# Scores with the cached keys two samples ahead of the turns, and page masks from one row of ones read at offsets

## The chip, the core and the metric

The kernel runs on one core of one Trainium2 chip. The metric is the device time of one execution in microseconds (us). The engines are TensorE (PE), VectorE (DVE), ScalarE (ACT) and GpSimd (POOL); SyncE (SP) issues loads. "PEld" in a profile is PE's loading of weights into its array, beside its products.

## What is computed

One layer of a decoder trunk for two groups with the same weights: a prompt of 256 rows and 8 samples of one row each, with 2048 cached keys and values per sample, in pages of 128 rows found through a page table. What bears on the change is the attention of the samples. A block is 256 cached rows, two pages; every head keeps the 3 blocks with the largest product of the query with the mean of their keys.

```python
def moba_attention(q, k, v, q_offset, slopes):
    ...
    k_mean = jnp.mean(kb.astype(jnp.float32), axis=2)
    ...
    gate = jnp.einsum('bshd,bnhd->bhsn', q.astype(jnp.float32), k_mean)
    gate = jnp.where(fully_past[None, None], gate, NEG)
    _, idx = lax.top_k(gate, ks)
    ...
        s_sel = jnp.einsum('bqhd,bhqnjd->bhqnj', q_c, k_sel)
        s_sel = jnp.where(ok_sel, s_sel - slopes[None, :, None, None, None] * dist_sel, NEG)
        ...
        scores = jnp.concatenate([s_sel.reshape(B, H, qc, ks * MOBA_BLOCK), s_own], axis=-1)
        p = jax.nn.softmax(scores, axis=-1)
```

Beside it stand a projection of the inputs (`w_in`) into queries, keys, values, two inputs of a gated convolution (a and b) and two sets of gates, a depthwise convolution over 31 taps, an output projection and a SwiGLU part.

## The kernel before

**Order.** The program is written by hand, one block for each engine. The engines run their own instructions in the written order and wait for each other by counting semaphores. No scheduler moves anything.

**Stages.** First come the modulation and the norm, then the tiles of queries, keys, values and of a0, b0 on PE (`split`, three products for each of 8 slices), up to about 110 us. Then comes a loop over `b` from 0 to 7, one turn for each sample and at the same time for each head of the prompt, up to about 304 us. Then follow the branches' projections, the output projection and the SwiGLU part, on PE nearly all the time.

**Keys.** A chunk is 8 pages of one sample, 128 partitions by 4096 words; sample b has the chunks 2b and 2b + 1, and "keys n" is chunk n. POOL issues the gathers (`gather_k`, `gather_v`, line 549), between its own work: before the loop between the remainders `rest` of the split weights (line 585, which need ACT's rounded copy `phi`), in the loop between the additions of the convolution's taps (line 574: 6, then 6, then 8 in a turn). Keys go round three places (`k_place`, two of `kring` and one of `wring`); a gather waits until `k_used` says that the chunk three before it has been read. Values of a sample go to `vring`, two chunks, once the sample before has been used.

**Scores.** DVE scores a sample in four steps. A step is `multiply` (line 1054: four pages of keys by the query, spread over the partitions by PE into bank `qbc`, line 1492) and `add_up` (line 1061, into `sall`). Before the loop stand the four steps of sample 0 and the first multiply of sample 1. In turn b the rest of sample b + 1 is spread between the small operations of the softmax; its multiply of step 0 stands at the turn's head.

**A turn.** PE sums the scores of the turn's sample over blocks (line 1628, needs `scored`), weighs the values of the sample before (line 1614, needs `p_ready` of that sample), and then takes the block sums copied by DVE (`gsT`, line 1157) to the gates (line 1639). DVE ranks the blocks and makes penalties (line 1187); PE spreads them to a mask (lines 1657 and 1659, with `inquad`: four squares of 128 columns, each with 32 columns of ones at its own place); DVE adds the mask (line 1196), takes the maximum (1199), which PE transposes (1668), and so on to `rinv` and the probabilities `pg` (`p_ready`, line 1233). In between PE runs tiles of the gates (line 1462), whose weights `mix0` to `mix6` come two turns ahead of their use at the earliest: a load waits for the last tile of the one two before. In turn 0 DVE also makes the samples' own scores (`own_scores`, lines 1086 to 1088), on which a product on PE (1644) and then ACT's copy of it (`sown`) wait.

The lines that set the distance:

```python
                def multiply_next(half):
                    if b + 1 < B:
                        multiply(b + 1, half)
                ...
                if b >= 1:
                    multiply_next(0)
                dve.wait_ge(gs_ready, b + 1)
                v.tensor_copy(gsT[:, :], sums_).then_inc(gst_ready, 1)
```

Of the kernel before, what the change touches and what calls it, by code (L numbers as in the profile page):

```python
# [5 lines left out]
F32 = mybir.dt.float32  # L6
F32R = mybir.dt.float32r
I32 = mybir.dt.int32
U32 = mybir.dt.uint32
ALU = mybir.AluOpType  # L10
# [3 lines left out]
P = 128  # L14
# [3 lines left out]
B = 8  # L18
R = S + B
H, DH = 8, 64  # L20
# [7 lines left out]
PG = 16  # L28
CH = 2
# [12 lines left out]
RING = 3  # L42
K_RING = 3


# [75 lines left out]
def program(nc, x_prompt, x_sample, cache_k, cache_v, state_conv, page_table, c_prompt, c_sample,  # L121
# [3 lines left out]
    with ExitStack() as ctx:  # L125
        def sb(name, shape, dt=F32):
            return ctx.enter_context(nc.sbuf_tensor(name, shape, dt))
# [27 lines left out]
        stepof = sb("stepof", [P, CH, H])  # L155
        inquad = sb("inquad", [P, QU, P], F32R)
        distm = sb("distm", [P, 384])
# [9 lines left out]
        gs = sb("gs", [P, KD, B + 1])  # L167
        sall = sb("sall", [P, 2, PG, H])
        s1 = sb("s1", [P, PG + 1, H])
# [296 lines left out]
        def _(pool):  # L466
# [43 lines left out]
            for h in range(H):  # L510
# [12 lines left out]
                                 base=0, pattern=[[1, NB], [-1, NB]], channel_multiplier=0))  # L523
            step(g.memset(inquad[:, :, :].bitcast(F32), 0.0))
            for q in range(QU):
                step(g.memset(inquad[0:H, q, 32 * q:32 * q + 32].bitcast(F32), 1.0))
            step(g.tensor_copy(posal[:, 0, :], spots[two, :]))
# [59 lines left out]
            for name in ON_POOL:  # L587
                rest(name)
                if name == "q1":
                    gather_k(0)  # L590
                if name == "k0":
                    gather_k(1)
                if name == "v0":
                    pool.wait_ge(acc_full, NUMBER[LAST_FILL["k"]] + 1)
                    gather_k(2)
                if name == "v2":
                    gather_k(3)
                if name == "v3":
                    gather_v(0, 0)
                if name == "b1":  # L600
                    gather_k(4)
            for b in range(B):
                add_taps(b, 0)
                if b == 0:
                    pool.wait_ge(acc_full, NUMBER["b1"] + 1)
                    gather_v(0, 1)
                else:
                    for c in range(CH):
                        gather_v(b, c)
                add_taps(b, 1)  # L610
                gather_k(CH * b + 5)
                add_taps(b, 2)
                gather_k(CH * b + 6)

# [311 lines left out]
        def _(dve):  # L926
# [130 lines left out]
            def add_up(b, half):  # L1057

                n = PER_STEP
                dve.wait_ge(k_used, STEPS * b + half + 1)  # L1060
                v.tensor_reduce(sall[:, b % 2, n * half:n * half + n, :].rearrange("p g h -> p (g h)"),  # L1061
                                prod[:, :, :].rearrange("p g (h d) -> p (g h) d", d=DH), AX.X, ALU.add)\
                    .then_inc(scored, 1)
# [16 lines left out]
            for n in range(4, 6):  # L1080
                head_norm(n)

            def own_scores():
# [53 lines left out]
            for b in range(B):  # L1137
                i, j = b // 2, b % 2

                def multiply_next(half):  # L1140
                    if b + 1 < B:
                        multiply(b + 1, half)

                def add_up_next(half):
                    if b + 1 < B:
                        add_up(b + 1, half)

# [5 lines left out]
                gn = gate[:, :].unsqueeze(2).to_broadcast([H, NB, NB])  # L1153
                if b >= 1:
                    multiply_next(0)
                dve.wait_ge(gs_ready, b + 1)
                v.tensor_copy(gsT[:, :], sums_).then_inc(gst_ready, 1)
                if b == 0:
                    own_scores()
                    dve.wait_ge(consts, 3)  # L1160
                    gated_glu(0)
                    dve.wait_ge(u_ready, 1)
# [28 lines left out]
                if b == B - 1:  # L1191
# [4 lines left out]
                at_s1 = mark(v.tensor_tensor(s1[:, 0:PG, :].rearrange("p g h -> p (g h)"),  # L1196
                                             sall[:, j, :, :].rearrange("p g h -> p (g h)"), mask_, ALU.add))
                dve.wait_ge(dve_step, at_s1)
# [153 lines left out]
        def _(pe):  # L1352
# [271 lines left out]
            for b in range(B):  # L1624
                i, j = b // 2, b % 2

                pe.wait_ge(scored, STEPS * (b + 1))
                mm(sums_, sall[:, j, :, :].rearrange("p g h -> p (g h)"), quad[:, :], start=True, stop=True)\
                    .then_inc(gs_ready, 1)
                if b == 0:  # L1630

                    to_rows("kn0", kT, 0, P)
                    to_rows("kn1", kT, P, P)
                else:
                    weigh_values(b - 1)
# [5 lines left out]
                if b == 0:  # L1641
                    pe.wait_ge(so_ready, 1)
                    bank = bank_for("so")
                    mm(bank[:, 0:B * H], ones[0:B, :], soq[:, 1, :], start=True, stop=True).then_inc(acc_full, 1)
                if b + 2 < B:
                    spread_query(b + 2)
                if b >= 1:
# [10 lines left out]
                for e in range(QU):  # L1658
                    ins = mm(mask_.rearrange("p (c j h) -> p c j h", c=CH, h=H), inquad[0:H, e, :],
                             blocks[:, e].unsqueeze(2).to_broadcast([H, CH, PC, H]), start=False, stop=e == QU - 1)  # L1660
# [129 lines left out]
```

## Time and profile before

| what | us |
|---|---|
| median of 3 runs | 578.17 |
| lowest and highest | 575.9, 578.57 |
| the profiled execution | 583.65 |
| its span | 581.9 |
| DVE idle just ahead of the loop | 11.3 |
| turn 4, from one copy of block sums to the next | 24.43 |
| turn 5, in the same way | 29.33 |

The profiled execution is one of its own, 5.5 us above the median; of its 583.65 us the span is what the trace covers, and the rest lies around it. A turn is counted here from DVE's copy of the block sums (line 1157) to the next such copy. In the timelines, a row gives the start, the duration, the engine, the line, the operation with its output and input, and the count; in brackets stand the idle time of the engine ahead of it and what ended that. Rows with a count above one are merged, and neighbouring operations overlap by about a tenth of a microsecond, since an engine starts the next while one drains.

### The profile page before, as it was taken

Reading aid. Unit: us, or ns where it says so; the run is one execution under the profiler, and the core shown is the slowest. Engines: PE = TensorE matmul, PEld = TensorE weight load, DVE = VectorE, ACT = ScalarE, POOL = GpSimd, SP = SyncE. Lnnn points to the kernel's source line nnn. Section 1 sums busy time; section 2 is a strip of 40 time slices with the busy share of each in tenths; the row PEclk is TensorE's granted clock in tenths of the full one; section 3 lists DMA queues with packets and bytes.
Section 4 is the critical chain, followed back from the end, with each engine's and each line's share of the span. In section 5 each row is a group of like instructions: output and inputs, shape, how many; then the busy total and the mean of one; then the engine's idle time right before and its main releaser. Section 6 shows DMA issues by size and latency. Waiting matters only on the chain.

```text
span 581.9 us, 10395 instructions
## 1 busy us (share of the span) xinstructions
PE 525.1 (90%) x4166; PEld 443.7 (76%) x4166; DVE 396.0 (68%) x609; ACT 292.1 (50%) x519; POOL 169.5 (29%) x232
## 2 busy tenths in 40 slices
PE   4769899998889898698979999989999999999997
PEld 3548678874645656364737999889999999999996
DVE  0733584389999999969965797778565656555441
ACT  3135343496877778745554452394444444434431
POOL 8416367178777686743010000000000000000000
PEclk9669896899989899979979999999999999999999
DMA  8999648669999999996994998898566455476501
GB/s 301 372 378 337 215 157 345 251 211 351 404 393 400 407 415 380 406 414 251 390 397 149 383 338 278 302 295 284 164 220 197 147 167 162 116 194 174 149 20 38
DMA packets 82127, 159.31 MB, mean 274 GB/s; under 512 B 2572, under 2 KB 61112, under 8 KB 76951
## 3 DMA queue, kind: packets, MB, share of 16 engines
q1 hardware_dynamic: 76256, 89.27, 46.1%
q0 software_dynamic: 5120, 67.71, 28.9%
q10 hardware_dynamic: 703, 1.67, 0.8%
q8 instruction: 33, 0.54, 0.4%
q14 instruction: 15, 0.12, 0.1%
HBM read 156.39 MB, written 2.72 MB: 273 GB/s over the span
## 4 chain that ended last, share of the span: by engine, by line
PE 52%; DVE 22%; DMA 12%; ACT 6%; issue 5%; POOL 2%; ACTq 1%; SPq 0%; DVEq 0%; POOLq 0%
PE acc L1590 11%; PE acc L1591 11%; PE acc L1592 11%; DVE prod L1054 6%; DMA wring<-in_w_in 5%; PE acc L1462 4%; DMA wring<-in_w_ada 4%; DVE sall L1061 3%; PE acc L1475 2%; DMA wring<-in_w_ffn_in 2%; DVE wlo L1126 2%; PE acc L1477 2%; PE acc L1476 2%; ACT L619 2%; PE chain L1614 2%
## 5 line engine op out<-in xcount | busy, mean ns | idle before, releaser
L1126 DVE TENSOR_TENSOR wlo<-wring,whi 128x1024 fp32r<-128x1024 f32 (+2 forms) x84 | 92.0, 1097 | 71.4 <-ACT whi L619 70.5
L619 ACT ACTIVATE whi<-wring 128x1024 fp32r<-128x1024 f32 (+2 forms) x84 | 79.9, 958 | 81.6 <-PE acc L1592 74.6
L1590 PE MATMUL acc<-xlo,whi 128*128 128x264 f32 x384 | 110.1, 287 | 0.4 <-DVE hT L1339 0.4
L1591 PE MATMUL acc<-xhi,wlo 128*128 128x264 f32 x384 | 108.9, 284 | 0.0
L1592 PE MATMUL acc<-xhi,whi 128*128 128x264 f32 x384 | 108.8, 283 | 0.0
L574 POOL TENSOR_TENSOR cvT<-cvT,cprod 128x256 f32<-128x256 f32 x120 | 87.7, 731 | 48.1 <-ACT cprod L619 33.2
L1462 PE MATMUL acc<-hT,wring 128*128 128x264 f32 x336 | 95.1, 428 | 6.0 <-DMA wring<-in_w_in 3.7
L1462 PEld LDWEIGHTS acc<-hT,wring 128*128 128x128 f32 x336 | 65.7, 207 | 21.0 <-DMA wring<-in_w_in 6.2
L1590 PEld LDWEIGHTS acc<-xlo,whi 128*128 128x128 f32 x384 | 72.3, 188 | 1.6 <-issue 0.6
L1061 DVE TENSOR_REDUCE sall<-prod 128x32 f32<-128x2048 f32 x32 | 73.0, 2280 | 0.4
L1591 PEld LDWEIGHTS acc<-xhi,wlo 128*128 128x128 f32 x384 | 72.4, 188 | 0.0
L1592 PEld LDWEIGHTS acc<-xhi,whi 128*128 128x128 f32 x384 | 72.0, 188 | 0.0
L619 ACT ACTIVATE cprod<-u,vt 128x256 f32<-128x256 f32 x120 | 53.6, 500 | 13.6 <-POOL cvT L574 12.5
L1591 PE MATMUL acc<-fhi,wlo 128*128 128x264 f32 x208 | 59.2, 284 | 0.0
L1592 PE MATMUL acc<-fhi,whi 128*128 128x264 f32 x208 | 58.9, 283 | 0.0
L1054 DVE TENSOR_TENSOR prod<-kring,qbc 128x2048 f32<-128x2048 f32 x22 | 50.0, 2274 | 1.3 <-PE qbc L1492 0.7
L1590 PE MATMUL acc<-flo,whi 128*128 128x264 f32 x176 | 50.0, 284 | 0.3 <-ACT yn L619 0.3
L619 ACT ACT_TABLE_LOAD x36 | 46.2, 1283 | 2.3 <-PEq L1779 1.7
L585 POOL TENSOR_TENSOR wrest<-wring,phi 128x1024 fp32r<-128x1024 f32 x14 | 33.5, 2395 | 41.4 <-ACT phi L619 41.4
L1475 PE MATMUL acc<-hsplit,phi 128*128 128x264 f32 x120 | 38.8, 323 | 0.8 <-POOL wrest L585 0.8
L1592 PEld LDWEIGHTS acc<-fhi,whi 128*128 128x128 f32 x208 | 39.1, 188 | 0.0
L1591 PEld LDWEIGHTS acc<-fhi,wlo 128*128 128x128 f32 x208 | 39.1, 188 | 0.0
(317 smaller groups left out, 914.4 us busy)
## 6 DMA issues: line engine op xcount, KB each, us to landing
wring<-in_w_ada SPq DMA_DIRECT2D x22, 1024.0 KB, 13.2
wring<-in_w_ffn_in SPq DMA_DIRECT2D x22, 1024.0 KB, 7.7
wring<-in_w_in SPq DMA_DIRECT2D x12, 1024.0 KB, 10.3
wring<-in_w_ffn_out SPq DMA_DIRECT2D x16, 704.0 KB, 5.7
more<-in_w_out SPq DMA_DIRECT2D x4, 1024.0 KB, 11.1
wring<-in_w_in SPq DMA_DIRECT2D x6, 512.0 KB, 16.8
wring<-in_w_in SPq DMA_DIRECT2D x4, 768.0 KB, 24.9
wring<-in_w_conv_proj SPq DMA_DIRECT2D x2, 1024.0 KB, 11.4
```

What stands on the lines that cost most here:

```text
L574: g.tensor_tensor(cvT[:, t, 0:S], cvT[:, t, 0:S], cprod[:, i % CONV_RING, :], ALU.add)\
L585: g.tensor_tensor(low, w, high.bitcast(F32), ALU.subtract).then_inc(rest_by_pool, 1)
L619: return nc.scalar.activation(out, in_, f, **kw)
L1054: v.tensor_tensor(prod[:, :, :], k_place[chunk % K_RING][:, g:g + n, :], qbc[b % 2][:, :].unsqueeze(1).to_broadcast([P, n, A]), ALU.mult). ...
L1061: v.tensor_reduce(sall[:, b % 2, n * half:n * half + n, :].rearrange("p g h -> p (g h)"), prod[:, :, :].rearrange("p g (h d) -> p (g h) d" ...
L1126: v.tensor_tensor(wlo[:, place, 0:n, :], w, whi[:, place, 0:n, :].bitcast(F32), ALU.subtract)\
L1462: ins = mm(bank[:, 0:R], w[:, k, P * t:P * t + P], src[:, k, :], start=k == 0, stop=k == KD - 1)
L1475: mm(bank[:, 0:R], high[:, k, :], hlo[:, k, :], start=k == 0, stop=False)
L1476: mm(bank[:, 0:R], low[:, k, :], hhi[:, k, :], start=False, stop=False)
L1590: mm(bank[:, 0:R], whi[:, place, k - k0, :], lo[:, k, :], start=k == 0, stop=False)
L1591: mm(bank[:, 0:R], wlo[:, place, k - k0, :], hi[:, k, :], start=False, stop=False)
L1592: ins = mm(bank[:, 0:R], whi[:, place, k - k0, :], hi[:, k, :], start=False, stop=k == nk - 1)
```

## The change

Scores run two samples ahead. Before the loop DVE now does the four steps of sample 1 in full, and turn b holds the four steps of sample b + 2, up to turn 5; turns 6 and 7 have none. So `sall` has three places in place of two. The multiply of step 0 stands behind the copy of the block sums, and turn 0 has one too. On PE the block sums of turn b wait for the probabilities of turn b - 1, because they share a bank, and the spread query for sample b + 2 comes right behind them, ahead of the values. On POOL, the first values are gathered behind weights v0, keys 3 behind v1, keys 4 behind b0 and keys 5, new there, behind b1; in the loop each turn gathers keys 2b + 6 and 2b + 7. The masks read one row of ones at four offsets, `onequad`, in place of four squares.

```diff
+S_RING = 3
+AHEAD_K = 2
...
-        inquad = sb("inquad", [P, QU, P], F32R)
+        onequad = sb("onequad", [P, 3 * 32 + P], F32R)
...
-        sall = sb("sall", [P, 2, PG, H])
+        sall = sb("sall", [P, S_RING, PG, H])
...
-            step(g.memset(inquad[:, :, :].bitcast(F32), 0.0))
-            for q in range(QU):
-                step(g.memset(inquad[0:H, q, 32 * q:32 * q + 32].bitcast(F32), 1.0))
+            step(g.memset(onequad[:, :].bitcast(F32), 0.0))
+            step(g.memset(onequad[0:H, 3 * 32:4 * 32].bitcast(F32), 1.0))
...
                     gather_k(2)
-                if name == "v2":
+                    gather_v(0, 0)
+                if name == "v1":
                     gather_k(3)
-                if name == "v3":
-                    gather_v(0, 0)
+                if name == "b0":
+                    gather_k(4)
                 if name == "b1":
-                    gather_k(4)
+                    gather_k(5)
...
-                gather_k(CH * b + 5)
+                gather_k(CH * b + 6)
                 add_taps(b, 2)
-                gather_k(CH * b + 6)
+                gather_k(CH * b + 7)
...
             for n in range(4, 6):
                 head_norm(n)
+            add_up(1, 0)
+            for half in range(1, STEPS):
+                score(1, half)
...
                 def multiply_next(half):
-                    if b + 1 < B:
-                        multiply(b + 1, half)
+                    if b + AHEAD_K < B:
+                        multiply(b + AHEAD_K, half)
...
-                if b >= 1:
-                    multiply_next(0)
                 dve.wait_ge(gs_ready, b + 1)
                 v.tensor_copy(gsT[:, :], sums_).then_inc(gst_ready, 1)
+                multiply_next(0)
...
                 pe.wait_ge(scored, STEPS * (b + 1))
-                mm(sums_, sall[:, j, :, :].rearrange("p g h -> p (g h)"), quad[:, :], start=True, stop=True)\
+                if b >= 1:
+                    pe.wait_ge(p_ready, b)
+                mm(sums_, sall[:, b % S_RING, :, :].rearrange("p g h -> p (g h)"), quad[:, :], start=True, stop=True)\
                     .then_inc(gs_ready, 1)
+                if b + AHEAD_K < B:
+                    spread_query(b + AHEAD_K)
...
-                if b + 2 < B:
-                    spread_query(b + 2)
```

On DVE, from the first multiply of sample 1 to the first operations of turn 0, there stood before:

```order
L1054 TENSOR_TENSOR prod<-wring,qbc1 128x2048
L1043 SCALAR_TENSOR_TENSOR qkvT<-qkvT,vt,psS 128x264
L1043 SCALAR_TENSOR_TENSOR qkvT<-qkvT,vt,psT 128x264
L1157 COPY gsT<-small 128x4
L1086 TENSOR_TENSOR cvT<-u,pvm 8x512
L1087 TENSOR_REDUCE s1<-cvT 8x8
```

The same place on DVE now (lines 1056 and 1063 are the multiply and the reduce, 1160 the copy of the block sums, 1091 the first of the samples' own scores):

```order
L1045 SCALAR_TENSOR_TENSOR qkvT<-qkvT,vt,psT 128x264
L1063 TENSOR_REDUCE sall<-prod 128x32
L1056 TENSOR_TENSOR prod<-wring,qbc1 128x2048
L1063 TENSOR_REDUCE sall<-prod 128x32
L1056 TENSOR_TENSOR prod<-kring,qbc1 128x2048
L1063 TENSOR_REDUCE sall<-prod 128x32
L1056 TENSOR_TENSOR prod<-kring,qbc1 128x2048
L1063 TENSOR_REDUCE sall<-prod 128x32
L1160 COPY gsT<-small 128x4
L1056 TENSOR_TENSOR prod<-kring,qbc0 128x2048
L1091 TENSOR_TENSOR cvT<-u,pvm 8x512
```

A reduce and three steps have come ahead of the copy, and one multiply of sample 2 between the copy and the own scores.

On PE, at the head of turn 1, the block sums, the values of sample 0, the gates, the spread query and the turned values stood so:

```order
L1628 MATMUL small<-quad,sall 128x4
L1614 MATMUL chain<-vring,pg 8x512 x16
L1639 MATMUL small<-gsT,stepof 8x4 x2
L1492 MATMUL qbc1<-qsplit,qsel 128x512
L1621 MATMUL psT<-headof,pvm 128x2 x4
```

The same place on PE now:

```order
L1634 MATMUL small<-quad,sall 128x4
L1496 MATMUL qbc1<-qsplit,qsel 128x512
L1618 MATMUL chain<-vring,pg 8x512 x16
L1647 MATMUL small<-gsT,stepof 8x4 x2
L1625 MATMUL psT<-headof,pvm 128x2 x4
```

The spread query has moved from behind the gates to behind the block sums.

## Rows read from the trace of the kernel before

**Rows 1.** The page, busy time, share of the span and instructions of each engine:

```profile
PE 525.1 (90%) x4166; PEld 443.7 (76%) x4166; DVE 396.0 (68%) x609; ACT 292.1 (50%) x519; POOL 169.5 (29%) x232
```

**Rows 2.** Turns 0, 4, 5, 6: length, PE, PEld, DVE, ACT, POOL, clock, DMA share, GB/s:

```profile
112.00:137.80 25.80, 24.17 (x138) 18.70 (x142) 23.89 (x33) 20.37 (x44) 17.04 (x23) 0.93 0.72 267
...
212.33:236.76 24.43, 20.87 (x120) 13.56 (x116) 24.02 (x32) 18.88 (x40) 18.47 (x25) 1.00 1.00 394
236.76:266.09 29.33, 23.11 (x120) 14.90 (x116) 24.14 (x31) 16.91 (x35) 17.36 (x23) 0.88 0.90 361
266.09:291.10 25.01, 22.23 (x115) 15.96 (x111) 23.56 (x36) 13.52 (x25) 1.90 (x2) 0.93 0.93 363
```

**Rows 3.** Timeline of DVE: two steps of sample 0, and the copy of turn 0:

```profile
69.92 2.29 DVE L1054 TENSOR_TENSOR prod<-kring,qbc 128x2048 f32<-128x2048 f32 x1
...
74.64 2.29 DVE L1054 TENSOR_TENSOR prod<-kring,qbc 128x2048 f32<-128x2048 f32 x1
...
110.64 0.16 DVE L1157 COPY gsT<-small 128x4 f32<-128x4 f32 x1 [11.31 <-PE small L1628]
```

**Rows 4.** Timeline of DVE, head of turn 2:

```profile
160.35 2.29 DVE L1054 TENSOR_TENSOR prod<-kring,qbc 128x2048 f32<-128x2048 f32 x1
162.56 0.15 DVE L1157 COPY gsT<-small 128x4 f32<-128x4 f32 x1
```

**Rows 5.** Timeline of PE, head of turn 2:

```profile
157.65 2.05 PE L1462 MATMUL acc<-hT,wring 128*128 128x264 f32 x8
160.27 0.38 PE L1628 MATMUL small<-quad,sall 128*128 128x4 f32 x2 [0.57 <-DVE sall L1061]
160.59 3.62 PE L1614 MATMUL chain<-vring,pg 128*8 128x512 f32 x32
...
164.20 0.50 PE L1492 MATMUL qbc<-qsplit,qsel 40*128 40x512 f32 x1
```

**Rows 6.** Waits of DVE from 115 to 290 us: total, times, longest:

```profile
DVE tiny L1221 <- ACT s L619: 4.5, 5, 1.6
DVE s L1215 <- PE small L1674: 3.2, 1, 3.2
```

**Rows 7.** Timelines of PE and DVE in turn 6:

```profile
271.06 0.60 PE L1659 MATMUL small<-pen,inquad 8*128 8x128 f32 x4
...
273.54 0.27 PE L1668 MATMUL small<-ident,tiny 128*8 128x128 f32 x1 [1.24 <-DVE tiny L1199]
273.65 3.70 PE L1462 MATMUL acc<-hT,wring 128*128 128x264 f32 x8
...
290.68 0.38 PE L1628 MATMUL small<-quad,sall 128*128 128x4 f32 x2 [0.51 <-DVE sall L1061]
...
272.79 0.27 DVE L1196 TENSOR_TENSOR s<-sall,small 128x128 f32<-128x128 f32 x1
```

**Rows 8.** Timeline of PE in turn 5, and the chain that ended last:

```profile
248.74 3.89 PE L1462 MATMUL acc<-hT,wring 128*128 128x264 f32 x8 [3.69 <-DMA wring<-in_w_in]
...
219.38 29.32 DMA wring<-in_w_in
```

**Rows 9.** Stretches, with the columns of rows 2:

```profile
113.00:116.70 3.70, 3.70 (x17) 3.52 (x17) 3.68 (x9) 0.69 (x3) 0.00 (x0) 0.54 0.77 285
218.00:221.50 3.50, 2.09 (x11) 1.48 (x11) 3.47 (x4) 3.47 (x9) 2.07 (x3) 1.00 0.87 300
```

**Rows 10.** ACT and POOL before v3; keys 5; the gathers' landing; DVE reads keys 5:

```profile
85.18 1.05 ACT L619 ACTIVATE phi<-wring 128x1024 fp32r<-128x1024 f32 x1
...
85.40 0.95 POOL L549 DMA_INDIRECT kring<-in_cache_k,rowof  x1 [0.15 <-issue]
...
129.32 0.96 POOL L549 DMA_INDIRECT wring<-in_cache_k,rowof  x1
...
DMA to landing us min/median/max: 11.1/13.6/15.1
...
149.14 2.27 DVE L1054 TENSOR_TENSOR prod<-wring,qbc 128x2048 f32<-128x2048 f32 x1
```

More of the change, by code:

```diff
@@ L1060, in add_up @@
                 dve.wait_ge(k_used, STEPS * b + half + 1)
-                v.tensor_reduce(sall[:, b % 2, n * half:n * half + n, :].rearrange("p g h -> p (g h)"),
+                v.tensor_reduce(sall[:, b % S_RING, n * half:n * half + n, :].rearrange("p g h -> p (g h)"),
                                 prod[:, :, :].rearrange("p g (h d) -> p (g h) d", d=DH), AX.X, ALU.add)\
@@ L1140, in multiply_next @@
                 def multiply_next(half):
-                    if b + 1 < B:
-                        multiply(b + 1, half)
+                    if b + AHEAD_K < B:
+                        multiply(b + AHEAD_K, half)
                 def add_up_next(half):
-                    if b + 1 < B:
-                        add_up(b + 1, half)
+                    if b + AHEAD_K < B:
+                        add_up(b + AHEAD_K, half)
                 gm = gate[:, :].unsqueeze(1).to_broadcast([H, NB, NB])
                 gn = gate[:, :].unsqueeze(2).to_broadcast([H, NB, NB])
-                if b >= 1:
-                    multiply_next(0)
                 dve.wait_ge(gs_ready, b + 1)
                 v.tensor_copy(gsT[:, :], sums_).then_inc(gst_ready, 1)
+                multiply_next(0)
                 if b == 0:
@@ L1196, in _ @@
                 at_s1 = mark(v.tensor_tensor(s1[:, 0:PG, :].rearrange("p g h -> p (g h)"),
-                                             sall[:, j, :, :].rearrange("p g h -> p (g h)"), mask_, ALU.add))
+                                             sall[:, b % S_RING, :, :].rearrange("p g h -> p (g h)"), mask_, ALU.add))
                 dve.wait_ge(dve_step, at_s1)
@@ L1627, in _ @@
                 pe.wait_ge(scored, STEPS * (b + 1))
-                mm(sums_, sall[:, j, :, :].rearrange("p g h -> p (g h)"), quad[:, :], start=True, stop=True)\
+                if b >= 1:
+                    pe.wait_ge(p_ready, b)
+                mm(sums_, sall[:, b % S_RING, :, :].rearrange("p g h -> p (g h)"), quad[:, :], start=True, stop=True)\
                     .then_inc(gs_ready, 1)
+                if b + AHEAD_K < B:
+                    spread_query(b + AHEAD_K)
                 if b == 0:
@@ L1658, in _ @@
                 for e in range(QU):
-                    ins = mm(mask_.rearrange("p (c j h) -> p c j h", c=CH, h=H), inquad[0:H, e, :],
+                    ins = mm(mask_.rearrange("p (c j h) -> p c j h", c=CH, h=H), onequad[0:H, 32 * (3 - e):32 * (3 - e) + P],
                              blocks[:, e].unsqueeze(2).to_broadcast([H, CH, PC, H]), start=False, stop=e == QU - 1)
```

## The prediction

> **What bounds the kernel now.** I read the page first, then the turns (the loop over the 8 samples) as stretches, then the timelines of VectorE (DVE) and TensorE (PE) where the change puts things, then the waits and the transfers. The page alone would point at PE, busy 90% of the span [rows 1]. That is an average over stages with different limits; the change lies in the turns, about 110 to 304 us, and so do its costs.
>
> In the turns three resources are nearly full [rows 2]. Turn 4 lasts 24.43 us: DVE works 24.02 of them, PE 20.87, the transfers have a share of 1.00. Which of them is waited for last decides. DVE's own waits in turns 0 to 6 are 4.5 us for ScalarE (ACT) and 3.2 us for PE, and none for a chunk of keys [rows 6]; PE in turn 2 waits for DVE before its block sums (0.57 us), with DVE starting its next step without a pause [rows 4, 5]. So DVE paces turns 0 to 6. What it does there is mostly scoring: four steps, each a multiply (2.29 us, [rows 3]) and a reduce as long. Before the loop the same engine sits idle for 11.3 us, up to 110.64 [rows 3]. The transfers keep pace but are not waited for, with one exception: in turn 5 the gate weights come late, PE stands 3.69 us, and that turn lasts 29.33 us in place of 24.4 [rows 2, 8].
>
> **The change, part by part.** The sum is made against the profiled execution: 583.65 us, of which the span is 581.9. It is 5.5 us above the median of the runs (578.17); that is about the size of the one late weight load, so the load may or may not be late in an ordinary run. I carry the difference over to the median.
>
> *Scoring of sample 1 ahead of the loop.* Before, only its first multiply stood there. Now a reduce and three whole steps follow the last normalisation, after which DVE has nothing to do from 110.64 - 11.31 = 99.33 us on [rows 3]. The reduce takes DVE to about 101.8; a step back to back costs 74.64 - 69.92 = 4.72 us [rows 3], three cost 14.2, and the last reduce ends near 115.9. The block sums of sample 0, which DVE waited for, were copied at 110.64. The hole swallows 11.3 us, and the rest sticks out: 115.9 - 110.64 = **+5.2 us**. If keys 3 came late it would be more, but their gather is issued earlier than before. Bounds: +4.7 to +5.7, half a microsecond of hand-overs either way.
>
> *The first multiply of turn 0.* Before, turn 0 had none in this place (it had been done ahead); now the first multiply of sample 2 stands between the copy and the samples' own scores. These feed a matrix product on PE, and ACT's first copy of the turn and PE's two input tiles a1 and b1 are queued behind that. Nothing can cover it: **+2.2 us**, the multiply of 2.29 less the 0.09 by which the next operation overlaps its end (162.56 against 160.35 + 2.29) [rows 4]. Together turn 0 ends 7.4 us later, because DVE still has its four steps in turns 0 to 5; no turn among these becomes shorter.
>
> *Order in turns 1 to 5.* PE's block sums no longer wait for DVE's reduce, but PE was not free much sooner: its tile ends 0.57 us before the sums begin at 160.27 [rows 5]. The sums move up by that. The multiply now comes behind the sums' copy and needs the spread query, which PE issues right behind the sums: 160.59 - 160.27 = 0.32 for the sums and 0.50 for the query from 159.70 make 160.5, plus a hand-over, against a start at 160.35 and 0.1 for the copy now ahead of it [rows 4, 5]. That is about 0.1 us a turn, **+0.5 us**; bounds 0 and +1.5. The values' products start about 0.2 us earlier, beside DVE's work, worth nothing.
>
> *Turn 6 without scoring.* This is where the four steps are taken away, 18 us of DVE's 23.6 [rows 2]. But PE works 22.23 of that turn's 25.01 us, and it is next. What PE waits for there and what goes: 0.57 us before its sums (as above), 1.0 of the 1.24 us before the transpose at 273.54 (the mask's products end at 271.06 + 0.60 = 271.66, but DVE adds them at 272.79, behind a multiply), and 0.51 us before the sums at 290.68 [rows 7]: **-2.1 us**. The lower bound is PE's idle time and its slow stretch together: 25.01 - 22.23 = 2.8 us, and 1.7 us of the eight products' 3.70 (turn 2 has eight in 2.05) [rows 5, 7], -4.5; the upper is 0. Turn 7 had no scoring before and keeps its length.
>
> *Gathers.* The first values and keys 3 are issued earlier, before the loop; keys 5, before issued at 129.32, now go out once the first multiplies of sample 1 are done, near 104. The gather that stood ahead of weights v3 is gone from there; that can give at most its 0.96 us of issue; but v3 also waits for ACT's rounded copy, ready at 85.18 + 1.05 = 86.23, and the gather ends at 86.35 [rows 10]: 0.1 us, taken as 0. One chunk of 2.1 MB (128 rows of 4096 words) moves from turn 0 to before it, where DMA has room: over turn 0 its share is 0.72 [rows 2]. From turn 0 on, the queue issues the same number of gathers between the same additions of taps as before, until turn 5, which has one fewer.
>
> *The late gate weights of turn 5.* They are issued at 219.38 and take 29.3 us [rows 8]. Just before, from 218 to 221.5, the transfers drop to 300 GB/s [rows 9]: the backlog is worked off in every turn, so a chunk saved at 129 us is no longer felt at 219. Taken as unchanged, 0; if the wait went, -4.8 (29.33 less 24.5, turns 4 and 5 [rows 2]).
>
> *The mask's row of ones* has the same four products of the same size; the fewer fills on GpSimd lie far ahead of its first wait for ACT. Nothing.
>
> Sum: 5.2 + 2.2 + 0.5 - 2.1 = **+5.8 us**: 589.4 for the profiled execution, **584.0** against the median.
>
> **A rule on the clock.** The granted clock is 0.54 from 113 to 116.7 us, the lower level of 1.2 GHz for nearly all of it, after small transposes and a pause of PE for DVE's scores [rows 9]; the product tiles that follow run at 2.4 GHz. With the change this pause grows by 7.4 us. The Trainium skill (TensorE: Matmul & The Clock Gate, Part 1: The HAM clock gate) says that an idle array falls to half rate and is released by activity. By this rule the tiles behind the longer pause still start slow once, as they do now, and the sum stays; were the engine to fall back once more in turn 0, it is the case for a time above mine, below.
>
> **The rivals.**
> Transfers, not DVE, pace the turns. For it: shares of 0.90 to 1.00 [rows 2]. Then the delay of turn 0 is absorbed and the chunk moved into the hole is gained: 2.1 MB at turn 4's 394 GB/s is 5.3 us, 572.9. It decides once a chunk lands after the step that reads it. Against it: keys 5, issued at 129.32, land at the latest 15.1 us on, at 144.4, and are read at 149.14 [rows 10]. Chance 0.14.
> The weights of turn 5 come in time, since one chunk is out of the way: 584.0 - 4.8 = 579.2, no measurable change. For it: they miss by 4 us only. Against it: the drop at 218. The Trainium skill (DMA: Bandwidth & Descriptors, Queues, rings and completion order) says that an engine takes turns between queues packet by packet; by that rule a load is slow whenever gathers are queued at all, however many, which speaks against relief. Chance 0.13.
> The change hides what it adds: PE, ACT or GpSimd catch up in turn 0 and the ends stay as they are, 578.2. They would need slack of 7.4 us in turn 0; PE works 24.17 of 25.8 [rows 2]. Chance 0.07.
> Slower still: PE's clock falls again in turn 0 (1.7 us, as in turn 6 [rows 7]), or the weights come late in a second turn (another 2 to 3 us): 584.0 + 4 = 588. Chance 0.11.
> My case, 584.0, has 0.55; its own range is 581.5 to 586.5.
>
> **How the numbers follow.** A change of 0.5%, 2.9 us, is about what a measurement of this kernel can tell from none. Faster by more: 0.14, the first rival. Within: 0.13 + 0.07 = 0.20. Slower: 0.55 + 0.11 = 0.66. The range must leave out at most 0.2: it takes in the second and third rivals and the slower one, and leaves out the first: 577.5 to 590.
>
> **What would show it.** In the changed profile: DVE scores without a gap up to 115.9 us and copies the block sums there, not at 110.6; the samples' own scores begin another 2.2 us later; turns 1 to 4 keep 24.4 to 25 us; turn 6 is near 23 us, and DVE is idle in most of it while PE is not. I am wrong if turn 0 ends less than 5 us late, if turns 1 to 5 become shorter than 24.4 us, if DVE waits for keys, or if turn 6 loses more than 4.5 us.

## The result, and the profile after

| | before | after |
|---|---|---|
| median of 10 runs each | 578.12 us (574.8 to 582.47) | 591.47 us (588.15 to 594.05) |
| ratio, 95% interval | | 1.023 (1.0193 to 1.0268) |
| profiled execution, span | 583.65, 581.9 us | 589.11, 587.4 us |
| DVE's copy of turn 0 | 110.64 us | 113.29 us |
| turns 0 to 6 | 27.16, 24.76, 24.96, 24.81, 24.43, 29.33, 25.01 | 28.50, 28.58, 25.08, 25.74, 25.83, 26.12, 23.25 |

The kernel is slower by 13.3 us. The forecast was slower by 5.8 us, with a range that ends at 590: the sign was right, the size was not. What the forecast did not have is a wait of DVE for chunks of keys. The two profiled executions are only 5.5 us apart; the section on the prediction says why they cannot stand for the medians.

The page, busy time by engine and the group of the multiplies, answers to [rows 1]. The last figures of the group are its idle time before and what ended most of it:

```profile
PE 524.1 (89%) x4166; PEld 444.1 (76%) x4166; DVE 395.2 (67%) x609; ACT 291.9 (50%) x519; POOL 169.4 (29%) x229
...
L1056 DVE TENSOR_TENSOR prod<-kring,qbc 128x2048 f32<-128x2048 f32 x22 | 50.1, 2276 | 7.9 <-DMA kring<-in_cache_k,rowof 6.7
```

Every engine is busy for as long as before, within 1 us. Nothing was added that takes time; time was lost in waiting. The turns as stretches, with the columns of [rows 2] (turns 0 to 6, from copy to copy):

```profile
113.29:141.79 28.50, 22.81 (x122) 19.20 (x126) 25.39 (x37) 18.02 (x38) 15.12 (x21) 0.83 0.60 222
141.79:170.37 28.58, 23.02 (x116) 15.23 (x114) 23.34 (x31) 19.15 (x41) 18.71 (x25) 0.88 0.91 354
170.37:195.45 25.08, 23.50 (x117) 15.41 (x116) 24.06 (x32) 18.52 (x40) 18.54 (x25) 0.86 0.93 353
195.45:221.19 25.74, 22.17 (x117) 14.67 (x116) 23.61 (x31) 18.98 (x40) 18.43 (x25) 0.93 1.03 403
221.19:247.02 25.83, 21.80 (x117) 14.57 (x116) 23.82 (x33) 19.02 (x41) 18.66 (x25) 0.93 0.98 384
247.02:273.14 26.12, 22.11 (x120) 14.57 (x123) 23.43 (x32) 18.48 (x39) 17.44 (x24) 0.93 0.99 375
273.14:296.39 23.25, 22.05 (x131) 15.35 (x127) 8.42 (x29) 13.22 (x25) 3.00 (x4) 1.00 0.86 332
```

Turn 6 is shorter, as forecast. Turns 1 to 5 take 131.35 us against 128.29 before, and the 128.29 hold the one late weight load (4.8 us), which did not occur here: without it the five turns grew by 7.9 us. DVE's waits, the view of [rows 6], say by what:

```profile
DVE tiny L1225 <- ACT s L621: 8.2, 5, 3.7
DVE prod L1056 <- DMA kring<-in_cache_k,rowof: 6.7, 3, 3.3
...
DVE prod L1056 <- DMA wring<-in_cache_k,rowof: 2.1, 2, 1.7
```

Before, there was no wait for keys. Now there are five, one at the head of each of turns 1 to 5, 8.7 us together. The first row is larger, but 3.73 of its 8.2 us stand in turn 6, where DVE has little else to do, and 1.72 in turn 0, where it was 1.57 before. DVE's timeline at the heads of turns 1 to 5 (the bracket is the idle time and what ended it):

```profile
113.29 0.15 DVE L1160 COPY gsT<-small 128x4 f32<-128x4 f32 x1
113.50 2.29 DVE L1056 TENSOR_TENSOR prod<-kring,qbc 128x2048 f32<-128x2048 f32 x1
...
145.19 2.29 DVE L1056 TENSOR_TENSOR prod<-kring,qbc 128x2048 f32<-128x2048 f32 x1 [3.26 <-DMA kring<-in_cache_k,rowof]
...
170.86 2.29 DVE L1056 TENSOR_TENSOR prod<-wring,qbc 128x2048 f32<-128x2048 f32 x1 [0.33 <-DMA wring<-in_cache_k,rowof]
...
197.43 2.29 DVE L1056 TENSOR_TENSOR prod<-kring,qbc 128x2048 f32<-128x2048 f32 x1 [1.82 <-DMA kring<-in_cache_k,rowof]
```

Turns 4 and 5 wait 1.60 and 1.72 us in the same way. The chain that ended last passes through four of these five transfers (here from 134 to 173 us; start, length, what worked):

```profile
134.64 0.73 POOL cvT L575
135.42 0.10 issue
135.51 9.66 DMA kring<-in_cache_k,rowof
145.19 2.30 DVE prod L1056
...
158.68 0.74 POOL cvT L575
159.46 0.09 issue
159.55 11.28 DMA wring<-in_cache_k,rowof
170.86 2.30 DVE prod L1056
```

Read it as a loop: GpSimd adds taps up to the place of the gather, the gather takes 10 to 11 us to land, DVE multiplies in the instant it has landed. Over the whole span the key gathers now have 7% of that chain, and were not among its costliest lines before; the share of all DMA is 13% against 12%, since the late weights have left it.

### The profile page after: what moved, and what is told of

Its sections match the earlier page's. It is cut to its first block, busy times and chain, and to the rows that moved or that the text cites. A ratio compares the mean times of both kernels' runs of the same rounds, so it can differ in the third digit from the quotient of the medians.

```text
span 587.4 us, 10399 instructions
## 1 busy us (share of the span) xinstructions
PE 524.1 (89%) x4166; PEld 444.1 (76%) x4166; DVE 395.2 (67%) x609; ACT 291.9 (50%) x519; POOL 169.4 (29%) x229
## 4 chain that ended last, share of the span: by engine, by line
PE 54%; DVE 16%; DMA 13%; ACT 6%; POOL 5%; issue 4%; ACTq 1%; POOLq 0%; SPq 0%; DVEq 0%
PE acc L1594 11%; PE acc L1595 11%; PE acc L1596 11%; PE acc L1466 6%; DVE prod L1056 5%; DMA wring<-in_cache_k,rowof 4%; DMA kring<-in_cache_k,rowof 3%; POOL cvT L575 3%; DMA cprod<-in_state_conv 2%; DMA wring<-in_w_ffn_in 2%; DVE wlo L1131 2%; PE chain L1618 2%; PE acc L1479 2%; DVE sall L1063 2%; PE acc L1481 2%
## 5 line engine op out<-in xcount | busy, mean ns | idle before, releaser
L1466 PE MATMUL acc<-hT,wring 128*128 128x264 f32 x336 | 96.7, 434 | 2.7 <-DMA wring<-in_w_in 2.3
```

The source lines that it names most:

```text
L1466: ins = mm(bank[:, 0:R], w[:, k, P * t:P * t + P], src[:, k, :], start=k == 0, stop=k == KD - 1)
```

## Experiments

All times are medians, of 10 runs each, but of 13 in experiment 9 and of 4 in experiments 2, 4 and 10. Each ratio is against the kernel before, run on the same chip between the others. Two theories stood at first: **late keys** (the readers moved ahead by more than the gathers did), and **order** (what the forecast summed: the scores that stick out before turn 0, the multiply added to it, hand-overs in the turns).

**1. The same kernel, its gathers one place earlier.** In each turn the first gather goes ahead of the taps, the second to where the first stood.

```diff
+                gather_k(CH * b + 6)
                 add_taps(b, 0)
 ...
-                gather_k(CH * b + 6)
+                gather_k(CH * b + 7)
                 add_taps(b, 2)
-                gather_k(CH * b + 7)
```

> The changed kernel, with each turn's first gather of keys issued at the turn's head, ahead of six additions of taps, and the second where the first stood. Theory A (the readers moved ahead by 3.5 steps and the gathers by one chunk, so a turn's first multiply finds its keys not landed): the 8.7 us of waits for keys at the heads of turns 1 to 5 go almost wholly, and the time falls from 591.5 to about 583 to 585, what is left being the overhang ahead of turn 0. Theory B (the transfers as a whole are the limit, so a chunk brought forward delays another): the waits for keys become waits for values or weights of the gates, and the time stays within 2 us of 591.5.

Measured 581.59 us, ratio 1.0069 (1.0033 to 1.0105). Keys 6 are issued at 111.55, as soon as DVE has read the chunk whose place they take, and the multiply of turn 1 has no wait. GpSimd's and DVE's timelines:

```profile
111.55 0.94 POOL L550 DMA_INDIRECT kring<-in_cache_k,rowof  x1 [8.47 <-DVE prod L1056]
...
141.30 2.27 DVE L1056 TENSOR_TENSOR prod<-kring,qbc 128x2048 f32<-128x2048 f32 x1
```

Two lines of issue moved, nothing else, and 2.3% of loss became 0.7%. Late keys are a cause, worth 9.3 us by this pair (13.3 less 4.0; with the two intervals, give or take 3). What is left, 4.0 us, is less than half of the loss, and no wait for keys is in it.

**2 and 3. A lead of half a sample in place of a whole one**, with the gathers where they stood before (2) and where the change put them (3). Both score two steps of sample 1 and the multiply of the third ahead of the loop.

```diff
-            add_up(1, 0)
-            for half in range(1, STEPS):
-                score(1, half)
+            LEAD = 2
+            for n in range(STEPS, STEPS + LEAD):
+                if n > STEPS:
+                    multiply(n // STEPS, n % STEPS)
+                add_up(n // STEPS, n % STEPS)
+            multiply((STEPS + LEAD) // STEPS, (STEPS + LEAD) % STEPS)
 ...
-                    if b + AHEAD_K < B:
-                        multiply(b + AHEAD_K, half)
+                    n = STEPS * (b + 1) + LEAD + half
+                    if n < STEPS * B:
+                        multiply(n // STEPS, n % STEPS)
 ...
-                multiply_next(0)
+                if b >= 1:
+                    multiply_next(0)
```

> Scores only half a sample (two steps) further ahead than before: no overhang ahead of turn 0 and no multiply in front of the own scores, but keys gathered at the places of the kernel before, so that the chunk read at a turn's head is the first one issued in the turn before it, as in the changed kernel. Theory A: DVE waits 5 to 9 us for keys, about 583 us. Theory O (the loss is the overhang and the multiply of turn 0, the gathers are hidden): no waits for keys, 576 us.

> Scores half a sample further ahead than before, with the changed kernel's gathers, and the next multiply ahead of the loop too: readers and gathers have moved by one chunk each. Both theories: no wait for keys, no overhang; turn 6 loses two of its four steps. About 2 us under the kernel before, 576. If it is slower than 579, something of the change other than lead and overhang costs: the order of a turn on TensorE or the earlier gathers.

Measured: with the old places 585.37 us, 1.0144 (1.006 to 1.0228); with the new ones 576.75 us, 0.9989 (0.9945 to 1.0033). DVE's waits in the first of the two; the second has none of these:

```profile
DVE prod L1055 <- DMA kring<-in_cache_k,rowof: 5.6, 3, 2.9
...
DVE prod L1055 <- DMA wring<-in_cache_k,rowof: 3.9, 2, 3.2
```

Again one pair differs in the gathers' places alone (before the loop too), and again by about what DVE waits for keys: 9.5 us of waits, 8.6 us of time. With four runs on one side that difference is good to some 4 us. The change's own places are early enough for half a sample of lead, and too late for a whole one.

**4. The samples' own scores ahead of the multiply in turn 0.** It tests the second term of my sum: that a multiply there delays all that hangs on the own scores. In turns 1 to 7 the order is unchanged.

```diff
-                multiply_next(0)
                 if b == 0:
                     own_scores()
+                    multiply_next(0)
+                else:
+                    multiply_next(0)
+                if b == 0:
 ...
```

> The changed kernel with the samples' own scores of turn 0 ahead of sample 2's first multiply. If the multiply delays everything behind the own scores, as predicted (2.2 us): 589.3. If turn 0 has other slack or the keys' arrival sets its end: 591.5.

Measured 592.97 us, 1.0273 (1.0191 to 1.0356): nothing gained. Turn 0 lasts 28.13 us in place of 28.50. The multiply is work that DVE does in that turn at one place or another, and the turn ends with DVE's work. My reason for the term (ACT's copy and PE's tiles are queued behind it) is not borne out.

**5 and 6. Both kernels without the key gathers after the sixth chunk.** From sample 3 on, the scores are those of older keys; all work and all other transfers stay. This takes late keys and the gathers' traffic out of both, so that the pair shows the order of work alone.

```diff
-                if chunk < CH * B:
+                if chunk < 2 * K_RING:
 ...
-                dve.wait_ge(k_full[chunk % K_RING], 16 * (chunk // K_RING + 1))
+                dve.wait_ge(k_full[chunk % K_RING], 16 * (min(chunk // K_RING, 1) + 1))
```

> The kernel before with key gathers only for the first 6 of 16 chunks; later steps read what lies in the places, so the samples' outputs from the fourth on are not the reference's. Transfers in the loop fall by almost half. Theory A (DVE paces the turns of the kernel before, transfers hidden but for a late weight load): 573 to 578 us. Theory B (transfers pace the turns): well under 570 us.

> The changed kernel with the same cut: no key gather after the sixth chunk, so no step after that can wait for keys. What is left against the kernel before with the same cut is the order of the work alone. Theory A: 4 to 8 us over it (4 as with the keys gathered at the head, 7 to 8 if the whole overhang ahead of turn 0 counts), the other 5 to 9 of the 13 us having been late keys. If late keys were not the cause: 13 us over it.

Measured 575.92 us, 0.9945 (0.9913 to 0.9978), and 582.03 us, 1.0048 (1.001 to 1.0086). The pair is apart by 6.1 us (5.2 by the means, give or take 2): that is the order of work, for which my sum said 5.8. Only the medians carry this. The two profiled executions, 579.64 and 578.62 us, do not show it. The first had the slow stretch ahead of the loop that experiment 7 brings up, and a turn of 26.98 us; the second had neither. And ten of sixteen chunks less make the kernel before only 0.55% faster. Transfers do not pace its turns; my first rival falls as a way to a gain.

**7. The row of ones alone**, in the kernel before (the fills that make it, as in the change, are left out of the cut).

```diff
 ...
-                    ins = mm(mask_.rearrange("p (c j h) -> p c j h", c=CH, h=H), inquad[0:H, e, :],
+                    ins = mm(mask_.rearrange("p (c j h) -> p c j h", c=CH, h=H), onequad[0:H, 32 * (3 - e):32 * (3 - e) + P],
```

> The kernel before with the row of ones alone. Expected 578, no change. Its profile also shows where a kernel before stands at the end of the preparations: in the profile I predicted from, the block sums of turn 0 began at 110.3 us; in those of the variants they begin at 105 to 109. If that is chance of the clock, about 105 to 107 here, and the idle time of DVE ahead of turn 0 is 6 to 8 us, not 11.3.

Measured 578.21 us, 0.9994 (0.9952 to 1.0036). Nothing, as forecast. Its profile is worth more than its time, though. Stretch 96 to 103 us, in the kernel before, here, and after the change (the last three figures are clock, DMA share, GB/s):

```profile
96.00:103.00 7.00, 7.00 (x27) 5.87 (x27) 2.17 (x3) 2.28 (x3) 4.69 (x2) 0.50 0.86 290
```

```profile
96.00:103.00 7.00, 6.96 (x57) 6.16 (x56) 0.36 (x1) 3.28 (x6) 4.86 (x3) 1.00 0.99 300
```

```profile
96.00:103.00 7.00, 7.00 (x55) 6.45 (x53) 6.76 (x5) 3.62 (x5) 5.72 (x3) 1.00 0.89 354
```

The granted clock is 0.50 in the one and 1.00 in the others, that is 1.2 against 2.4 GHz, with PE busy throughout in all three. With it, in this kernel the copy of turn 0 comes at 104.75 us, after a pause of 8.4 us (I had expected 105 to 107, and 6 to 8), and not at 110.64 after 11.3 [rows 3]:

```profile
104.75 0.16 DVE L1156 COPY gsT<-small 128x4 f32<-128x4 f32 x1 [8.38 <-PE small L1627]
```

**8. The order within the turn alone**, in the kernel before: sums, spread query, copy, then the multiply of the sample that is next.

```diff
+                dve.wait_ge(gs_ready, b + 1)
+                v.tensor_copy(gsT[:, :], sums_).then_inc(gst_ready, 1)
                 if b >= 1:
                     multiply_next(0)
-                dve.wait_ge(gs_ready, b + 1)
-                v.tensor_copy(gsT[:, :], sums_).then_inc(gst_ready, 1)
 ...
+                if b + 2 < B:
+                    spread_query(b + 2)
 ...
-                if b + 2 < B:
-                    spread_query(b + 2)
```

> The kernel before with the turn's new order alone (spread query right behind the block sums, multiply behind the copy of the sums), one sample ahead as before. Predicted +0.5 us, bounds 0 and +1.5: 578.6. Above 580 the order costs more than was worked out, since the copy now waits for the sums with no multiply ahead of it.

Measured 581.91 us, 1.0066 (1.0026 to 1.0107). With a lead of one sample the sums need the reduce that DVE has only just done, so every copy from turn 2 on waits:

```profile
163.57 0.16 DVE L1155 COPY gsT<-small 128x4 f32<-128x4 f32 x1 [0.48 <-PE small L1628]
```

The version costs 3.8 us, give or take 2.4, above the 1.5 that I had set as the bound. The new waits account for 2.4 us of it: five of 0.48, since the copy of turn 7 waits 0.48 us in the kernel before as well. Where the rest lies is not shown. The changed kernel has this order and not this wait: its scores are done a turn earlier, and the copies of turns 1 to 5 stand without a bracket. The new order needs the longer lead to be free.

**9. Half a sample of lead, with turn 6's two steps in its later places.** Experiment 3 has no late keys and little that sticks out before the loop, but its turn 6 is long. Here the two steps that are left for turn 6 stand in its third and fourth place.

```diff
+                def step_at(half):
+                    n = STEPS * (b + 1) + LEAD + half - (LEAD if b == B - 2 else 0)
+                    return n if half >= (LEAD if b == B - 2 else 0) and n < STEPS * B else None
 ...
```

> The version half a sample further ahead, with the two steps left for turn 6 moved from its front (ahead of the penalties and the maximum, for which PE waits 0.57 and 1.42 us, after which its products run 1.7 us longer at the lower clock) to its back, where DVE is idle. If turn 6 is set by that chain through PE it falls from 26.8 to about 23.3 us, as in the changed kernel: about 574 us, 0.5 to 0.9% under the kernel before. If turn 6 is bound by PE's work alone: 576.8, as the version it stems from.

Measured 574.88 us, 0.9956 (0.9925 to 0.9987). Turn 6 went from 26.81 us in experiment 3 to 23.82 (its stretch, columns of [rows 2]; experiment 3 first):

```profile
255.91:282.72 26.81, 23.80 (x131) 16.38 (x127) 17.15 (x33) 13.33 (x25) 3.00 (x4) 0.94 0.81 318
```

```profile
265.33:289.15 23.82, 22.11 (x131) 15.35 (x127) 17.15 (x34) 13.80 (x26) 2.99 (x4) 1.00 0.95 368
...
201.29 3.89 PE L1476 MATMUL acc<-hT,wring 128*128 128x264 f32 x8 [9.97 <-DMA wring<-in_w_in]
```

This version is the fastest of all, by 0.4% against the kernel before, which is about the least that a measurement can tell. The last line is from PE's timeline: in this execution the gate weights came 10 us late in turn 3, more than in any other profile here. It took 582.32 us, 7.4 above the median of its version, so its turn 6 can be read and its length cannot.

**10. The first gather later by four additions of taps.** If late keys are the cause, a dose more must cost a dose more.

```diff
-                for i in conv_part(b, part):
+                for n, i in enumerate(conv_part(b, part)):
+                    if part == 2 and n == 4:
+                        gather_k(CH * b + 6)
 ...
-                gather_k(CH * b + 6)
                 add_taps(b, 2)
```

> The changed kernel with each turn's first gather of keys four additions of taps (about 3.5 us) later still. Theory A (the chunk read at a turn's head sets the length of turns 1 to 5): every such turn grows by about 3.5 us, the waits for keys from 9 to 20 us and more, the time from 591.5 to about 605 to 608. Theory B (the late keys are a symptom of full transfers): 591 to 594.

Measured 613.4 us, 1.0673 (1.0611 to 1.0735). DVE's waits:

```profile
DVE prod L1057 <- DMA kring<-in_cache_k,rowof: 20.4, 3, 8.0
DVE prod L1057 <- DMA wring<-in_cache_k,rowof: 13.2, 2, 7.3
```

33.6 us in place of 8.7, 24.9 more in five turns; the time rose by 23.6 us over the changed kernel (36.95 against 13.35 above before). Nearly every microsecond of delay is in the end of the kernel. There is no slack left to take it up. The dose was larger than the 3.5 us a turn that I had counted, and so was the time (613.4 against 605 to 608): from the issue to the moment DVE is ready there are 2.3 to 3.0 us here, 3.5 less than in the changed kernel in turn 0, and 6.6 to 8.7 less in turns 1 to 4.

## Why the prediction failed, point by point

**The step that failed is the last sentence of "Gathers"**: "From turn 0 on, the queue issues the same number of gathers between the same additions of taps as before". With that, a late chunk of keys stood in the sum at nothing. The sentence is true and answers the wrong question. It compares issue with issue. What matters is the stretch from a chunk's issue to its reader, and the readers moved. The multiply at the head of turn b+1 now reads the first chunk of sample b+3, where it read that of sample b+2: two chunks further on. At each place of the queue the gather is one chunk further on. The other chunk is taken from the time that a gather has to land.

It can be counted from the diff. Take the chunk read at the head of turn b+1. Before, it is chunk 2b+4, the second gather of turn b-1: a whole turn of DVE's time ahead. After, it is chunk 2b+6, the first gather of turn b, the same turn. For keys 6 that is, before (GpSimd's timeline; its reader is in [rows 4] at 160.35) and after:

```profile
137.31 0.96 POOL L549 DMA_INDIRECT kring<-in_cache_k,rowof  x1 [0.15 <-POOL cvT L574]
```

```profile
135.51 0.95 POOL L550 DMA_INDIRECT kring<-in_cache_k,rowof  x1
```

Before: 160.35 - 137.31 = 23.0 us to land in. After: DVE was ready at 145.19 - 3.26 = 141.93, 6.4 us after the issue; the gather took 9.66. In all five turns, in us:

| first gather of turn | 0 | 1 | 2 | 3 | 4 |
|---|---|---|---|---|---|
| before: from its issue to the next copy of block sums | 8.5 | 11.5 | 11.1 | 12.1 | 10.6 |
| after: from its issue until DVE is ready for it | 6.4 | 11.0 | 8.8 | 9.2 | 9.0 |
| after: from its issue until it has landed | 9.7 | 11.3 | 10.6 | 10.8 | 10.7 |
| after: DVE's wait | 3.3 | 0.3 | 1.8 | 1.6 | 1.7 |

The first line of the table could be had from the trace of before, and the prediction's own row had landings of 11.1 to 15.1 us [rows 10]. So the subtraction would have shown the place to be too late. I made it once, for keys 5 in the kernel before, 149.14 - 129.32 = 19.8 us, and only against a rival.

The cost by the pairs of runs: 7.2 us (13.3 less the 6.1 of experiments 5 and 6), 9.3 (experiment 1), 8.6 (2 and 3). The waits in the profile are 8.7 us and turns 1 to 5 grew by 7.9. These agree on 7 to 9 us, which is more than half of the 13.3. The 7.2 is what the order of work leaves over, so that it adds up to 13.3 proves nothing by itself; the evidence is that the other pairs, measured without it, come out near it.

**The scores that stick out before turn 0: forecast +5.2.** The mechanism is right, and its size depends on the pause that swallows it. Where PE had the clock of 0.50 in 96 to 103 us, the pause was 11.3 us (before, experiment 8); where it had 1.00, 8.4 (experiment 7). After the change PE's sums were done at 106.07 + 0.39 = 106.46, and the copy came 6.8 us behind, at 113.29:

```profile
106.07 0.39 PE L1634 MATMUL small<-quad,sall 128*128 128x4 f32 x2
...
113.49 0.25 PE L1647 MATMUL small<-gsT,stepof 128*8 128x4 f32 x4 [5.59 <-DVE gsT L1160]
```

The end of DVE's scoring was put near 115.9 and came at 113.3. It took 16.3 us, as summed (16.6 from 99.33), but began at 96.95; the earlier start and the shorter pause both go with the clock of 1.00. Against the kernel before at the same clock (experiment 7, 104.75) the start moved by 8.5 us; against the profile that I had, by 2.65. That is one reason why the two profiled executions are only 5.5 us apart where the medians are 13.3: the one before held both the slow stretch and the late weights (4.8 us). My step "I carry the difference over to the median" took for granted that what was peculiar to the one profile would stay in both kernels. 589.4 was named for the profiled execution, and 589.11 was measured; that agreement is chance, since the sum behind it lacked 7 us.

**The multiply in turn 0: forecast +2.2.** Wrong, by a slip in counting. Turn 0 went from 27.16 to 28.50, +1.3, and only +0.4 against experiment 7's 28.13. DVE's groups over turn 0, copy to copy, before:

```profile
L1054 DVE TENSOR_TENSOR prod<-kring,qbc 128x2048 f32<-128x2048 f32 x3 | 6.8, 2275 | 0.0
L1054 DVE TENSOR_TENSOR prod<-wring,qbc 128x2048 f32<-128x2048 f32 x1 | 2.3, 2269 | 0.0
```

and after:

```profile
L1056 DVE TENSOR_TENSOR prod<-kring,qbc 128x2048 f32<-128x2048 f32 x2 | 4.6, 2278 | 0.1
L1056 DVE TENSOR_TENSOR prod<-wring,qbc 128x2048 f32<-128x2048 f32 x2 | 4.5, 2271 | 0.0
```

Four multiplies in both. A turn was counted from copy to copy, and before, the multiply of turn 1 stood ahead of that turn's copy, that is, at the end of turn 0. The change adds one at the head and takes that one away. I charged the first and did not credit the second. What is left against the profile before is mostly a wait of 0.95 us for ACT, and experiment 7 has that too, with 0.71. Experiment 4 shows the same from the other side: the place of the multiply does not matter, since DVE's work up to the next copy is the same.

**Order in turns 1 to 5: forecast +0.5.** No wait for the sums is left there, as said. That the copy would need a hand-over was taken from the lead of one sample, and holds there (experiment 8, 0.48 us a turn); it does not apply to a lead of two. With no late keys and the clock at 1.00, four of turns 1 to 5 last 24.0 to 24.5 us in experiment 5 and 23.8 to 24.6 in experiment 6: no cost of the order within a turn shows there.

**Turn 6: forecast -2.1.** 25.01 to 23.25, -1.8. Right, and by the steps named: PE's sums in turn 6 have no wait, the transpose waits 0.17 us in place of 1.24, and PE works 22.05 of the 23.25 us. As to the eight products at half rate [rows 7], they ran at 2.01 us here, within my lower bound.

```profile
281.10 0.27 PE L1674 MATMUL small<-ident,tiny 128*8 128x128 f32 x1 [0.17 <-DVE tiny L1203]
281.21 2.01 PE L1466 MATMUL acc<-hT,wring 128*128 128x264 f32 x8
```

**The row of ones: 0.** Right (experiment 7).

**The order's terms together** were +5.8 and measured 6.1 (experiments 5 and 6) and 4.0 (experiment 1), each good to 2 us or more. By profiles it is 8.5 + 0.4 - 1.7 = 7.2 us between two with the fast clock before turn 0 (experiment 7 and after), and 4.1 + 0.7 - 1.8 = 3.0 between two with the slower one (before, and experiment 10, whose copy of turn 0 comes at 114.71 and whose turns 0 and 6 last 27.85 and 23.24). The sum came out between these, with parts that were each off: the multiply that isn't there, and a hole that is not always 11.3 us wide.

**The rivals.** "Transfers pace the turns" named the very point that decided ("once a chunk lands after the step that reads it"), and I used it for a gain alone, and tested it on one chunk, the one that could not be late. The case for a longer time was priced with clock and weights, at +4; a wait for keys was named only among the signs that would make me wrong, without a price. That is where the range failed. As an estimate from the rows of before: the five distances in the first line of the table, 8.5 to 12.1 us, fall short of the landings of [rows 10] by 3 us in all at the shortest landing (11.1) and by 14 at the median one (13.6). Such a rival would have put the upper end near 598.

**The late weights.** I took them as unchanged. They cost 4.8 us in the profile before and none in the profile after; PE waited 1.65 us for such a load in experiment 7 and 10 us in experiment 9. They were late in three of the twelve profiles, one of them with the half-sample lead; what decides it was not tried, and stays open.

**The clock.** In the pause of PE ahead of turn 0, and behind it, the granted clock is 0.50, from 109.3 to 121.3 us at least, longer than the stretch in [rows 9]:

```profile
109.30:113.30 4.00, 0.00 (x0) 0.00 (x0) 3.96 (x3) 0.00 (x0) 0.00 (x0) 0.50 0.32 135
113.30:117.30 4.00, 0.25 (x4) 0.15 (x4) 3.87 (x7) 0.00 (x0) 0.00 (x0) 0.50 0.00 0
117.30:121.30 4.00, 3.91 (x17) 3.79 (x18) 3.97 (x9) 0.22 (x1) 0.00 (x0) 0.50 0.33 119
121.30:125.30 4.00, 4.00 (x27) 3.79 (x27) 3.90 (x9) 2.87 (x7) 1.64 (x3) 0.80 0.45 155
```

So the tiles behind the longer pause start slow once, as forecast. By the Trainium skill (TensorE: Matmul & The Clock Gate, Part 1: The HAM clock gate) an idle array falls to half rate and is released by activity; the trace agrees here. For the stretch ahead of the loop the rule does not decide: PE is busy for 6.96 to 7.00 of 7 us there in every profile, at either level (last section).

## What to carry to other kernels

When a reader is moved ahead in a program, move its loads by as many buffers, and check it by subtraction for each turn: the reader's new time less the load's issue, against the longest landing in the trace. Comparing the loads' own places before and after says nothing, since they can be unchanged and late. And when a forecast is carried from one profiled execution to a median, name each stretch of it that may be peculiar to that execution; here the one before held two such stretches, late weights of 4.8 us and a start of the loop 5.9 us later than in experiment 7, and so the profiles were 5.5 us apart where the medians were 13.3.

## What the runs showed that I had not expected

The same work before turn 0 gets one of two clocks. In 96 to 103 us the granted clock was 0.50 in the kernel before, in experiment 5 and in experiment 8, 0.56 and 0.57 in experiments 4 and 10, and 1.00 in the other seven profiles, with PE busy for 6.96 to 7.00 of the 7 us in every one; the block sums of sample 0 then came at 110.2 to 111.1, 109.2 to 109.3, or 103.0 to 106.1 us. What sets it is open. The longer lead alone is not it: both levels occur without it, and 1.00 and 0.57 with it. The row of ones is not ruled out: the three profiles at 0.50 are the three kernels that still have the four squares, and none of the nine with the row is at 0.50. Against it stands that the row alone left the median where it was (experiment 7); with one profile of each version this cannot be settled.

The clock inside a turn has a price, too. In experiment 1, whose turns have no late transfer at all, the turns alternate (turns 1 to 4):

```profile
141.23:165.75 24.52, 20.45 (x116) 13.52 (x108) 24.21 (x31) 19.15 (x41) 18.74 (x25) 1.00 0.92 366
165.75:192.98 27.23, 23.63 (x117) 15.56 (x116) 25.01 (x33) 18.63 (x40) 18.46 (x25) 0.87 1.02 399
192.98:217.21 24.23, 20.60 (x117) 13.64 (x116) 23.86 (x32) 18.98 (x41) 18.45 (x25) 1.00 0.99 374
217.21:243.72 26.51, 23.66 (x117) 15.73 (x116) 24.18 (x32) 19.01 (x41) 18.50 (x25) 0.87 1.01 408
```

At 1.00 a turn lasts 24.2 to 24.5 us, at 0.87 26.5 to 27.2 us, with the same instructions. That the clock is what lengthens them is read from these rows and was not tested; in the slow ones DVE waits 1.85 and 1.96 us for ACT in one place (nothing above 0.3 us in the fast ones). In the changed kernel none of turns 1 to 5 is at 1.00; in experiment 6, which is the same kernel without late keys, four of five are. Some of what late keys cost may thus come by way of PE's clock; how much was not separated.
